# Stick-breaking attention: the sums over later keys from an operand split in two F32R halves, two passes with the 0/1 masks, without the running sums

## What was changed

`esp`, the softplus as one float32 operand, is replaced by two F32R operands, `esh` (the rounded high half) and `esl` (the rest). The masks `later_key` and `ones` are copied once into F32R (`exact`). For each half and each key block behind this one PE adds a matmul with ones, so no running sum is kept. In a unit DVE now makes the log-sigmoid first, then the softplus in place in `el`, masks it, copies it to `esh` and subtracts to `esl`; PE waits for the last of these. `eq`, `ek`, `rqs`, `rks` and `rmix` take the place of tiles of the norm.

```diff
-        esp = at("esp", [P, 2, 10 * P])
+        esh = at("esh", [P, 2, 10 * P], F32R)
+        esl = at("esl", [P, 2, 10 * P], F32R)
+        exact = at("exact", [P, 2, P], F32R)
...
             def later_sums(p):
                 for hd in range(2):
                     u, jb = 2 * p + hd, 3 - p
-                    pe.wait_ge(e_sp, 8 * i + u + 1)
+                    pe.wait_ge(e_sl, 8 * i + u + 1)
                     if p:
                         pe.wait_ge(e_t2, 8 * i + u - 1)
-                    if p >= 2:
-                        pe.wait_ge(e_run, 4 * i + 2 * (p - 2) + hd + 1)
                     to = bank[5 + hd]
-                    mm = nc.tensor.matmul(to[:, 0:S - jb * P], later_key, packed(esp, hd, jb), start=True, stop=jb == 3)
-                    if jb < 3:
-                        mm = nc.tensor.matmul(to[:, P:S - jb * P], ones, packed(esp, hd, jb + 1), start=False, stop=True)
+                    for part in (esh, esl):
+                        last = part is esl
+                        mm = nc.tensor.matmul(to[:, 0:S - jb * P], exact[:, 0, :], packed(part, hd, jb),
+                                              start=not last, stop=last and jb == 3)
+                        for kb in range(jb + 1, 4):
+                            mm = nc.tensor.matmul(to[:, (kb - jb) * P:S - jb * P], exact[:, 1, :], packed(part, hd, kb),
+                                                  start=False, stop=last and kb == 3)
                     mm.then_inc(e_rc, 1)
...
+            nc.scalar.activation(exact[:, 0, :], later_key, ACT.Copy)
+            nc.scalar.activation(exact[:, 1, :], ones, ACT.Copy)
...
                 if u >= 2:
-                    act.wait_ge(e_t, 8 * i + u - 1)
+                    act.wait_ge(e_sl, 8 * i + u - 1)
...
-                z = bank[2 + u % 3][:, 0:w]
-                nc.vector.scalar_tensor_tensor(packed(esp, hd, jb), z, 0.0, el[:, hd, 0:w],
-                                               ALU.max, ALU.add).then_inc(e_sp0, 1)
-                dve.wait_ge(e_sp0, 8 * i + u + 1)
-                nc.vector.tensor_tensor(packed(esp, hd, jb, 0, P), packed(esp, hd, jb, 0, P), before, ALU.mult).then_inc(e_sp, 1)
+                z, soft_plus = bank[2 + u % 3][:, 0:w], el[:, hd, 0:w]
                 if u >= 4:
                     dve.wait_ge(e_w0, 8 * i + u - 3)
-                nc.vector.scalar_tensor_tensor(et[:, u % 4, 0:w], z, 0.0, el[:, hd, 0:w],
-                                               ALU.min, ALU.subtract).then_inc(e_t, 1)
+                nc.vector.scalar_tensor_tensor(et[:, u % 4, 0:w], z, 0.0, soft_plus,
+                                               ALU.min, ALU.subtract).then_inc(e_sp, 1)
+                dve.wait_ge(e_sp, 2 * (8 * i + u) + 1)
+                nc.vector.scalar_tensor_tensor(soft_plus, z, 0.0, soft_plus, ALU.max, ALU.add).then_inc(e_t, 1)
+                dve.wait_ge(e_t, 8 * i + u + 1)
+                nc.vector.tensor_tensor(el[:, hd, 0:P], el[:, hd, 0:P], before, ALU.mult).then_inc(e_sp, 1)
+                dve.wait_ge(e_sp, 2 * (8 * i + u) + 2)
+                nc.vector.tensor_copy(packed(esh, hd, jb), soft_plus).then_inc(e_sh, 1)
+                dve.wait_ge(e_sh, 8 * i + u + 1)
+                nc.vector.tensor_tensor(packed(esl, hd, jb), soft_plus, packed(esh, hd, jb).bitcast(F32),
+                                        ALU.subtract).then_inc(e_sl, 1)
...
-            def running_sum(u):
-                hd, jb, w = unit(u)
-                nc.vector.tensor_tensor(packed(esp, hd, jb, P), packed(esp, hd, jb, P), packed(esp, hd, jb + 1),
-                                        ALU.add).then_inc(e_run, 1)
...
-            for u in (2, 3):
-                log_weight(u)
-                running_sum(u)
+            log_weight(2)
+            log_weight(3)
...
-            for u in (4, 5):
-                log_weight(u)
-                running_sum(u)
+            log_weight(4)
+            log_weight(5)
```

More of the change, by code:

```diff
@@ L489, in build @@
         swap = at("swap", [P, P])
-        eq, ek, ev = (at(name, [P, S]) for name in ("eq", "ek", "ev"))
+        eq, ek = xf[:, 0, :], xf[:, 1, :]
+        ev = at("ev", [P, S])
         rqt, rkt, rvt, rgt = (at(name, [P, S]) for name in ("rqt", "rkt", "rvt", "rgt"))
@@ L493, in build @@
         ks = at("ks", [P, S])
-        rqs = at("rqs", [P, S])
-        rks = at("rks", [P, S])
-        rmix = at("rmix", [P, S])
+        rqs, rks, rmix = ssq, rstd, lnv
         er = at("er", [P, 2, S])
@@ L512, in build @@
         e_l = sem("e_l")
-        e_sp0 = sem("e_sp0")
         e_sp = sem("e_sp")
@@ L520, in build @@
         act_turn = sem("act_turn")
-        e_run = sem("e_run")
+        e_sh = sem("e_sh")
+        e_sl = sem("e_sl")
         e_o = sem("e_o")
@@ L807, in dve_head_scaled @@
                 dve.wait_ge(e_r, 2 * i + j + 1)
-                nc.vector.scalar_tensor_tensor((qs, ks)[j][:], (eq, ek)[j][:], egain[:, j:j + 1],
+                nc.vector.scalar_tensor_tensor((qs, ks)[j][:], (eq, ek)[j], egain[:, j:j + 1],
                                                er[:, j, :], ALU.mult, ALU.mult).then_inc(e_qkv, 1)
```

## The program it belongs to

```python
def stick_breaking_attention(q, k, v):
    ...
        z = jnp.einsum('bhqd,bhkd->bhqk', qi.astype(jnp.float32), kf) * scale
        mask = key_pos[None, :] < q_pos[:, None]
        log_beta = jax.nn.log_sigmoid(z)
        log_1m_beta = jnp.where(mask, -jax.nn.softplus(z), 0.0)
        suffix = lax.cumsum(log_1m_beta, axis=3, reverse=True) - log_1m_beta
        w = jnp.where(mask, jnp.exp(log_beta + suffix), 0.0)
        return jnp.einsum('bhqk,bhkd->bhqd', w, vf)
```

## Where the time went without the edit

| | |
|---|---|
| median of 3 runs | 2127.41 us |
| profiled execution, its time / its span | 2128.43 us / 2126.3 us |
| PE busy | 1991.3 us, 94% of the span |
| DVE busy | 1143.3 us, 54% |
| ACT busy | 680.9 us, 32% |
| POOL busy | 821.3 us, 39% |
| 980 to 1000 us: PE, DVE, ACT, POOL busy of 20 | 20.00, 12.72, 12.43, 4.76 |
| 920 to 940 us: PE, DVE, ACT, POOL busy of 20 | 18.11, 15.17, 11.05, 2.80 |
| granted clock, 920 to 940 and 940 to 960 us | 0.99 and 0.93 |
| L168, DVE cast of a weight tile 128x1024, SBUF to SBUF, in 850 to 1110 us | 28 times, mean 755 ns |

### One profiled run, no edit

One profiled execution on the slowest core, in us unless ns is written; L12 is line 12 of the kernel. 1 busy time (PEld: TensorE's weight loads), 2 busy tenths in 40 slices (PEclk: granted clock), 3 DMA queues, 4 the chain that ended last, 5 costly groups with the idle time before them and its releaser, 6 DMA issues.

```text
span 2126.3 us, 27571 instructions
## 1 busy us (share of the span) xinstructions
PE 1991.3 (94%) x9960; PEld 1563.7 (74%) x9960; DVE 1143.3 (54%) x1977; ACT 680.9 (32%) x1248; POOL 821.3 (39%) x428
## 2 busy tenths in 40 slices
PE   5999999787998996999998999999899999999999
PEld 4786777566777874666767888888578877888887
DVE  5718998576995434555445555522444335555411
ACT  3115566223552114444423333300322214333200
POOL 1451221234774443222224444444233334444444
PEclk9999999899999997999999999999999999999999
DMA  3631010111201222111112222233222222222232
GB/s 120 168 113 37 31 41 31 60 70 53 77 31 60 90 95 83 55 60 53 57 61 81 98 99 99 91 107 103 68 71 78 70 80 81 90 98 99 99 123 75
DMA packets 55151, 167.60 MB, mean 79 GB/s; under 512 B 8064, under 2 KB 16128, under 8 KB 54800
## 3 DMA queue, kind: packets, MB, share of 16 engines
q1 hardware_dynamic: 47760, 155.22, 21.1%
q10 hardware_dynamic: 7296, 11.08, 1.9%
HBM read 157.88 MB, written 2.10 MB: 75 GB/s over the span
## 4 chain that ended last, share of the span: by engine, by line
PE 37%; issue 34%; POOL 12%; DVE 11%; SPq 2%; DMA 1%; ACTq 1%; ACT 1%; POOLq 0%; DVEq 0%
POOL wlo L160 11%; PE bank L177 6%; PE bank L179 6%; PE bank L178 6%; SPq L142 2%; DVE prob L1502 2%; DVE ssb L1489 2%; PE bank L332 1%; PE bank L2438 1%; PE bank L2440 1%; PE bank L2439 1%; PE bank L333 1%; PE bank L334 1%; DVE sb__137 L2253 1%; PE bank L966 1%
## 5 line engine op out<-in xcount | busy, mean ns | idle before, releaser
L160 POOL TENSOR_TENSOR wlo<-raw,whi 128x1024 fp32r<-128x1024 f32 x244 | 587.5, 2408 | 968.7 <-DVE whi L168 968.7
L168 DVE CAST whi<-raw 128x1024 fp32r<-128x1024 f32 x288 | 204.0, 709 | 585.2 <-PE bank L179 355.2
L177 PE MATMUL bank<-xh,whi 128*128 128x512 f32 x736 | 289.3, 393 | 12.5 <-POOL wlo L160 9.3
L178 PE MATMUL bank<-xl,whi 128*128 128x512 f32 x736 | 288.3, 392 | 0.0
L179 PE MATMUL bank<-xh,wlo 128*128 128x512 f32 x736 | 288.2, 392 | 0.0
L573 PE MATMUL bank<-xh,whi 128*128 128x512 f32 x424 | 177.3, 418 | 1.5 <-POOL wlo L160 1.5
L177 PEld LDWEIGHTS bank<-xh,whi 128*128 128x128 f32 x736 | 139.5, 189 | 43.9 <-POOL wlo L160 11.0
L575 PE MATMUL bank<-xh,wlo 128*128 128x512 f32 x424 | 165.9, 391 | 0.0
L574 PE MATMUL bank<-xl,whi 128*128 128x512 f32 x424 | 165.2, 390 | 0.0
L179 PEld LDWEIGHTS bank<-xh,wlo 128*128 128x128 f32 x736 | 139.3, 189 | 29.1
L178 PEld LDWEIGHTS bank<-xl,whi 128*128 128x128 f32 x736 | 139.4, 189 | 28.9
(11 more groups left out here) (366 smaller groups left out, 3959.1 us busy)
## 6 DMA issues: line engine op xcount, KB each, us to landing
raw<-in_weights_dram SPq DMA_DIRECT2D x288, 512.0 KB, 3.2
h<-in_x_dram SPq DMA_DIRECT2D x1, 2048.0 KB, 7.6
sz<-su SPq DMA_DIRECT2D x128, 16.0 KB, 1.8
out_dram<-h ACTq DMA_DIRECT2D x4, 512.0 KB, 3.0
etab<-in_even_tables_dram ACTq DMA_DIRECT2D x1, 1730.0 KB, 6.5
x_kh<-kvc_h ACTq DMA_DIRECT2D x2, 256.0 KB, 3.8
x_kl<-kvc_l ACTq DMA_DIRECT2D x2, 256.0 KB, 5.3
x_vh<-kvc_h ACTq DMA_DIRECT2D x2, 256.0 KB, 8.7
```

What stands on the lines that cost most here:

```text
L160: nc.gpsimd.tensor_tensor(wlo[:, s % 2, :], raw[:, s, :], whi[:, s % 2, :].bitcast(F32), ALU.subtract).then_inc(w_lo, 1)
L168: nc.vector.tensor_copy(whi[:, t_of_4 % 2, :], raw[:, t_of_4, :]).then_inc(w_hi, 1)
L177: nc.tensor.matmul(to, w_h, pe_h, start=first and k == 0, stop=False)
L178: nc.tensor.matmul(to, w_h, pe_l, start=False, stop=False)
```

## A guess before measuring

PE was taken to set the pace, waiting on DVE ahead of the last sums. PE's saving against DVE's longer chain gave -0.8 to +1.8 us a pass, about +4 us in four passes: 2131.5 us, range 2122 to 2140.

## Measured

Change in run time: +0.82%.

The changed kernel takes 2146.22 us (median of 4 runs, 2140.85 to 2149.95), the kernel before 2127.64 us (median of 4): slower by 18.6 us, ratio 1.0082 with a 95% interval of 1.0066 to 1.0098. The prediction was 2131.5 us, 2122 to 2140.

The account below looks back on a forecast made before the run.

Parts of the forecast that it names:

- PE sets the pace: In the changed passes PE is busy 18 to 20 of every 20 us; one recurring wait, 1.89 us, ahead of the last sums.
- PE's matmuls: Sums over later keys: float32 7.0 us a pass becomes F32R 4.4 us, saving 2.6 us a pass, 10 us in all.
- Without the running sums: On DVE the running sums go, 128-column ones averaging 1055 ns; only one of 0.4 us is taken off the chain.
- the 10 us forecast for PE: PE's saving in the sums over later keys, 2.6 us a pass, 10 us in all four passes.
- DVE's added chain: Last pair of units: copy and subtraction add about 1.1 us twice, less 0.4 us; PE's start moves 938.6 to about 940.4.
- The last sums themselves: Behind PE's wait: 2.2 us at full clock, 938.6 to 943.5 before at clock 0.93; no better clock expected after a longer wait.
- The end of the last sums: They end between 942.7 and 945 us instead of 943.5: -0.8 to +1.8 us a pass, rather the upper part.
- The forecast of +4 us: Net slowdown over the four changed passes, from the upper part of -0.8 to +1.8 us a pass.
- The strongest way to the other side: DVE's chain fits its idle time, wait stays near 1.9 us, PE saves some 7 us: 2120 us; faster by over 0.2%: 0.19.

## Review

### Why the prediction was too low

The main cause of the measured 18.6 us: the copies and subtractions that split each unit in two halves lie in a chain of DVE and ACT that PE waits for, and PE's last sums behind that wait run at half the clock. With PE's new matmuls, DVE's new order and no running sums, but without the copies and subtractions (so without the low half), the kernel was faster than before (ratio 0.9970, 2121.77 us); with them it is slower (ratio 1.0082). The difference of the ratios, 0.0112, is 24 us for 64 small DVE instructions. Put into the kernel before by themselves, with its matmuls and running sums kept, the copies and subtractions cost 21.5 us (2149.27 us).

- PE sets the pace, and its place to watch is the wait ahead of the last sums of each pass: right. PE's waits for DVE in these passes grew from 7.5 to 24.8 us.
- PE's matmuls would save 2.6 us a pass: the right sign, but over twice the size. At the full clock the four steps of sums took 0.36, 1.22, 1.96 and 3.08 us before and take 0.39, 0.88, 1.65 and 2.58 us in their new form, 6.6 against 5.5 us, so 1.1 us a pass. Two passes of F32R over 128 columns gained nothing over one float32 matmul, and the new form has many of them. The prediction took one rate for all widths and said that no row showed the narrow ones.
- Without the running sums: left out of the sum except for 0.4 us. With the new matmuls, no running sums and DVE's old order, but no copies and subtractions, the last sums of the second pass started 22.8 us after the pass's first transposes, against 25.3 us before. These 2.5 us are a gain that the prediction had not counted, although the row of the 1055 ns running sums was there: one of them took 2.35 us, beside a subtraction of POOL, and DVE's next steps, ACT's and the last pair of units stood behind it. In the first pass that running sum took 0.28 us, and the gain was only 0.5 us. This kernel was 9.4 us faster than before (2118.39 us). That it is near the 10 us forecast for PE is luck, with less from the matmuls and more from DVE.
- DVE's added chain: this is the step that failed. A copy and a subtraction at 512 columns were priced at 1.1 us, and they measured 0.43 and 0.69 us; but the prediction counted them twice, for the last pair of units only. The pairs are in series: ACT begins a pair after the exponentials of an earlier one, those wait for DVE's differences, and DVE makes these behind the softplus of the pair between. From the kernel without copies and subtractions to the whole change, the start of the last sums of the second pass moved from 23.0 to 28.3 us, 5.3 us. Leaving out the subtractions alone moved it back by 4.1 us, three pairs' worth and not one (0.69 us twice). Against the kernel before it is +3.0 us, where 1.8 us was forecast, because the running sums gave 2.5 us back. In the first pass, where they had cost nothing extra, it is +5.8 us. DVE is busy for 16.78 of the 20 us from 920 to 940 us: its idle time lay in other places of the chain.
- The last sums themselves, "no better" after a longer wait: right for the second pass, where they took 4.8 us before and 4.7 us after, and wrong as a figure for all four. The prediction read the clock of the last sums as 0.93, the mean of 20 us; over exactly those sums it was 0.64 in two passes and 1.00 in the first and the last, behind the same wait of 1.9 us. After the change it was 0.50 to 0.52 in all four, and the last sums took 4.57 to 4.72 us instead of 2.58 at 1.00. In the first and the last pass they had taken 3.1 us, so there the clock's fall was wholly new: +1.5 and +1.6 us. With matmuls that nobody needs put in the wait, and nothing else changed, the passes got 6.8 us shorter in the trace and the median fell from 2146.22 to 2141.0 us. The Trainium skill, "TensorE: Matmul & The Clock Gate", section "What's actually happening", says that the array's clock is gated down to half when TensorE has been idle and released when it is busy; this trace agrees, with 0.50 behind the wait and 1.00 behind 18 dense matmuls in its place.
- The end of the last sums: forecast as -0.8 to +1.8 us a pass, measured (start of a pass's first transposes to its second group) as +7.3, +2.9, +2.9 and +4.6 us. Sum: +17.7 us, and 18.6 us by the medians. The forecast of +4 us was four later starts of 1.8 us, less 0.8 us a pass in the last sums; measured were +14.7 us in the starts and +3.0 us in the last sums. So of the 13.7 us between them, 7.5 us are the chain and 6.2 us the last sums, their clock and the narrow matmuls. The first and the last pass were not looked at by themselves.
- The strongest way to the other side, DVE's chain fitting into its idle time, did not happen; with the split left out the kernel takes 2121.77 us, near the 2120 us of that case.

What stays open: the waits of single DVE instructions beside POOL, and with them what the running sums had cost, were read from traces and not tried alone. Whether a wait of 1.9 us ends with the clock still high differs between the passes of one trace, and the runs do not show what decides it. Whether less precision (one half) would do is another question than the one asked here.

### What to carry to other kernels

When a cheap TensorE form needs its operand prepared by another engine, price the preparation once for every link of the chain that stands between two of TensorE's waits, not once for the last unit; low busy shares do not show that it fits. Then look at what the longer wait does to the granted clock, since the work behind the wait is paid at that clock; take the clock over exactly that work, not as the mean of a long stretch, and in every pass. Work placed in the wait can recover part of both: moving 12 matmuls of the next projection into it (6 in the first pass) took the kernel from 2146.22 to 2133.48 us, still above the 2127.64 us of before.

### What the runs showed of the hardware

- Narrow F32R matmuls that each load weights of their own did not get cheaper in step with their columns: once a run of them was under way, those with 128 columns started 0.11 us apart, and with 256 and 128 columns in turn a pair took 0.23 us. On the timeline of the kernel after:

```profile
920.77 0.28 PE L672 MATMUL bank<-esl,exact 128*128 128x128 f32 x1
920.89 0.27 PE L672 MATMUL bank<-esh,exact 128*128 128x128 f32 x1
921.00 0.28 PE L672 MATMUL bank<-esl,exact 128*128 128x128 f32 x1
921.11 0.44 PE L574 MATMUL bank<-xh,whi 128*128 128x512 f32 x1
```

  That is 0.9 ns a column, against 0.43 ns at 512 columns. The Trainium skill, "TensorE: Matmul & The Clock Gate", section "LDWEIGHTS (loading the stationary operand)", gives a weight load in ns as its columns divided by 1.2, which is an estimate of 107 ns for 128 columns; the 0.11 us between starts agrees with the load being the floor, which no run tried by itself.
- DVE instructions with two SBUF operands waited for POOL. In the kernel after, the two masks of 0.29 us each (L858) from 934.35 us took 2.00 us together and went on when POOL's 2.39 us subtraction (933.61) was over; in the kernel before it was a running sum that took 2.35 us beside such a subtraction. The Trainium skill, "SBUF — State Buffer", section "Who interferes with whom", says that a DVE instruction with two SBUF inputs contends with a GpSimd instruction that reads SBUF; these rows agree. Where it hits matters: the masks at 934.35 us are off ACT's path, the running sum was on it.
- The granted clock changes in the middle of dense work, in both directions. In the second pass of the kernel before, behind a wait of 1.89 us, the first group of the last sums (938.57 to 939.50) ran at 1.00, and the next 1.26 us at 0.51: the clock fell after TensorE had gone back to work. In the first pass of the kernel with the new matmuls but without the copies and subtractions, the third of four groups of the last sums still took 1.1 us (877.29 to 878.39) and the fourth 0.65 us.
